# Nine projection chunks computed from seven half-size products each, in a two-layer decoder step

## The edit

A chunk X W (512x1024 by 1024x512) is cut into halves along each of its three sizes. Seven products of half-size blocks (256 x 512 by 512 x 256) replace the eight. Their operands are blocks, or sums of blocks that VectorE writes: four of X for each of the four weight matrices (`x_sum`), four of W for each chunk (`w_sum`). Results are summed in PSUM banks, and then by copies on ScalarE and additions on VectorE. Nine chunks take this form: 1, 2, 4, 8, 9, 11, 12, 16 and 17. VectorE's page loop is written out, with additions between its pages. The 128-column turns of the prompt's compressed keys use bank 7 in place of bank 5. Some stores and loads wait for the new sums, and the row gate of layer 0 (`rows_gate`) stands after the attention.

```diff
+            HC = CH // 2
+            FAST = {1: (1, "in0"), 2: (0, "in0"), 4: (0, "in0"), 8: (0, "out0"), 9: (1, "out0"), 11: (1, "in1"), 12: (0, "in1"), 16: (1, "out1"), 17: (0, "out1")}
+            FAST_NO = {n: c for c, n in enumerate(FAST)}
...
+            def x_part(stage, r, j):
+                lo = r * HC
+                if stage == "in0":
+                    return xnT[:, 4 * j:4 * j + 4, lo:lo + HC]
+                if stage == "out0":
+                    at = (RQ, SG)[j] * HW + lo
+                    return z[:, 0:NHP, at:at + HC]
+                if stage == "in1":
+                    return xn1[:, 2 * j:2 * j + 2, :, lo:lo + HC]
+                return z[:, 2 * j:2 * j + 2, GATE:BG].rearrange("p s (k n) -> p s k n", k=2)[:, :, :, lo:lo + HC]
...
+            def w_part(n, j, c):
+                return wring[:, FAST[n][0], j * KT // 2:(j + 1) * KT // 2, c * HC:(c + 1) * HC]
...
+                def product(bank, x, w, first, sem_):
+                    for m in range(2):
+                        for k in range(KT // 2):
+                            mm = pe.matmul(ps[:, bank, m * HC:(m + 1) * HC], x(k)[:, m * P:(m + 1) * P], w[:, k],
+                                           start=(first and m == 0 and k == 0), stop=(k == KT // 2 - 1), skip_group_check=True)
+                    mm.then_inc(sem_, 1)
+                def fast_project(n, then, first=True, last=True):
+                    slot, stage = FAST[n]
+                    after_fast = n - 1 in FAST
+                    def part(r, j):
+                        a = x_part(stage, r, j)
+                        return lambda k: a[:, k // 2, k % 2] if stage in ("in1", "out1") else a[:, k]
+                    def total(name):
+                        a = x_sums(stage, name)
+                        return lambda k: a[:, k]
+                    if first:
+                        pe.wait_ge(*w_loaded_at(n))
+                        if after_fast:
+                            pe.wait_ge(*free_at(n - 1, "p7"))
+                            pe.wait_ge(*added_at(n - 1, "p7"))
+                        else:
+                            pe.wait_ge(bank_free, 5 * n + 1)
+                        product(0, part(0, 0), w_part(n, 0, 0), True, mm_done)
+                        then.get("p1", lambda: None)()
+                    if not last:
+                        return
+                    pe.wait_ge(*added_at(n - 1, "p2")) if after_fast else pe.wait_ge(bank_free, 5 * n + 3)
+                    product(2, part(0, 1), w_part(n, 1, 0), True, mm_added)
+                    then.get("p2", lambda: None)()
+                    pe.wait_ge(*added_at(n - 1, "p3")) if after_fast else pe.wait_ge(bank_free, 5 * n + 2)
+                    pe.wait_ge(*x_sum_at(stage, "s1"))
+                    pe.wait_ge(*w_sum_at(n, "t1"))
+                    product(1, total("s1"), w_sums(n, "t1"), True, mm_done)
+                    then.get("p5", lambda: None)()
+                    pe.wait_ge(*x_sum_at(stage, "s2"))
+                    pe.wait_ge(*w_sum_at(n, "t2"))
+                    pe.wait_ge(*free_at(n, "p1"))
+                    product(0, total("s2"), w_sums(n, "t2"), False, mm_done)
+                    then.get("p6", lambda: None)()
+                    pe.wait_ge(*x_sum_at(stage, "s4"))
+                    pe.wait_ge(*free_at(n, "p5"))
+                    product(1, total("s4"), w_part(n, 1, 1), False, mm_added)
+                    then.get("p3", lambda: None)()
+                    pe.wait_ge(*x_sum_at(stage, "s3"))
+                    pe.wait_ge(*w_sum_at(n, "t3"))
+                    pe.wait_ge(*free_at(n, "p6"))
+                    product(0, total("s3"), w_sums(n, "t3"), False, mm_done)
+                    then.get("p7", lambda: None)()
+                    pe.wait_ge(*added_at(n - 1, "p4")) if after_fast else pe.wait_ge(bank_free, 5 * n + 4)
+                    pe.wait_ge(*w_sum_at(n, "t4"))
+                    product(3, part(1, 1), w_sums(n, "t4"), True, mm_added)
+                    then.get("p4", lambda: None)()
                 def project(n, slot, turned, before, width=CH, lhs=by_token, turned_out=False):
 
-
-
+                    if n in FAST:
+                        fast_project(n, {})
+                        project_rows(n, slot, turned, before, width)
+                        return
+                    if n - 1 in FAST:
+                        pe.wait_ge(*free_at(n - 1, "p7"))
+                        pe.wait_ge(*added_at(n - 1, "p4"))
...
+                pe.wait_ge(mix_T, NT)
+                fast_project(NCHUNK0, {}, last=False)
                 values(NSTEP - 1)
-                out0_tile(1, range(KT - 1))
                 pe.wait_ge(sb_mixed, NHP)
-                for t in range(2):
-                    out0_tile(t, range(KT - 1, KT))
...
+                fast_project(NCHUNK0, {"p5": sum_rows, "p3": turn_rows}, first=False)
                 project_rows(NCHUNK0, 0, mix_T, 0)
-                pe.wait_ge(w_loaded[1], 16 * 5)
-                for t in range(NT):
-                    project_tile(NCHUNK0 + 1, 1, t, mix_T, 0, lhs=mixed0)
-                    if t:
-                        turn_x(1, t - 1)
+                fast_project(NCHUNK0 + 1, {"p4": lambda: turn_x(1, 0)})
                 project_rows(NCHUNK0 + 1, 1, mix_T, 0)
+                turn_x(1, 1)
...
+                    if n in FAST:
+                        fast_project(n, {("p2", "p6", "p7", "p4")[t]: partial(between, 4 * c + t) for t in range(NT)})
+                        project_rows(n, slot, xnT_ready, 5, lhs=normed1_rows)
...
+                pe.wait_ge(n_p, 2 * NUNIT)
+                fast_project(16, {"p1": lambda: pe.wait_ge(n_mix, HN // 2), "p4": turn_rows1})
+                project_rows(16, 1, rows_T, -NT)
+                fast_project(17, {"p7": lambda: project_rows(17, 0, rows_T, -NT)})
...
+                def copy_part(n, name):
+                    bank, r, c = {"p1": (0, 0, 0), "p5": (1, 1, 1), "p6": (0, 0, 1), "p7": (0, 1, 0)}[name]
+                    act.wait_ge(*done_at(n, name))
+                    nc.scalar.activation(part_out(n, r, c), bank_part(bank), ACT.Copy).then_inc(bank_free, 1)
...
+                def x_sum(stage, name):
+                    shaped = two_by_two if stage in ("in1", "out1") else (lambda a: a)
+                    if name in ("s2", "s4"):
+                        dve.wait_ge(*x_sum_at(stage, {"s2": "s1", "s4": "s2"}[name]))
+                    out = shaped(x_sums(stage, name))
+                    if name == "s1":
+                        add = TT(out, x_part(stage, 1, 0), x_part(stage, 1, 1), ALU.add)
+                    elif name == "s2":
+                        add = TT(out, shaped(x_sums(stage, "s1")), x_part(stage, 0, 0), ALU.subtract)
+                    elif name == "s4":
+                        add = TT(out, x_part(stage, 0, 1), shaped(x_sums(stage, "s2")), ALU.subtract)
+                    else:
+                        add = TT(out, x_part(stage, 0, 0), x_part(stage, 1, 0), ALU.subtract)
+                    add.then_inc(sum_x, 1)
+                def w_sum(n, name):
+                    dve.wait_ge(*w_loaded_at(n))
+                    if n - 1 in FAST:
+                        dve.wait_ge(*{"t1": done_at(n - 1, "p5"), "t2": done_at(n - 1, "p6"), "t3": done_at(n - 1, "p7"),
+                                      "t4": summed_at(n - 1, "p4")}[name])
+                    if name in ("t2", "t4"):
+                        dve.wait_ge(*w_sum_at(n, {"t2": "t1", "t4": "t2"}[name]))
+                    a, b = {"t1": (w_part(n, 0, 1), w_part(n, 0, 0)), "t2": (w_part(n, 1, 1), w_sums(n, "t1")),
+                            "t3": (w_part(n, 1, 1), w_part(n, 0, 1)), "t4": (w_part(n, 1, 0), w_sums(n, "t2"))}[name]
+                    TT(w_sums(n, name), a, b, ALU.subtract).then_inc(sum_w, 1)
+                def add_part(n, name):
+                    bank, r, c, first = {"p2": (2, 0, 0, "p1"), "p3": (1, 0, 1, "p6"), "p7": (0, 1, 1, "p5"), "p4": (3, 1, 0, "p7")}[name]
+                    dve.wait_ge(*(done_at(n, name) if name == "p7" else summed_at(n, name)))
+                    dve.wait_ge(*free_at(n, first))
+                    dve.wait_ge(*free_at(n, "p7")) if name == "p7" else None
+                    TT(part_out(n, r, c), part_out(n, r, c), bank_part(bank), ALU.add).then_inc(added, 1)
+                def residual_part(n, name):
+                    bank, r, c = {"p1": (0, 0, 0), "p5": (1, 1, 1), "p6": (0, 0, 1), "p7": (0, 1, 0)}[name]
+                    dve.wait_ge(*done_at(n, name))
+                    TT(part_out(n, r, c), part_out(n, r, c), bank_part(bank), ALU.add).then_inc(bank_free, 1)
+                dve.wait_ge(xnT_ready, 5)
+                for name in ("s1", "s2", "s4", "s3"):
+                    x_sum("in0", name)
+                for name in ("t1", "t2", "t3", "t4"):
+                    w_sum(SK, name)
                 dve.wait_ge(s_aux, 16)
                 head_norm(SQ, "gain_sq")
```

(225 more changed lines are left out.)

153 lines of the change are left out of this document (87 added, 66 removed).

## The computation

```python
def _layer0(x, ...):
    z = _rmsnorm(x, norm_g) @ w_in                  # 1024 x 4096: eight sections of 512
    rq, rk, rv, rg, sq, sk, sv, sg = jnp.split(z, 8, axis=-1)
    ...                                             # retention on rq, rk, rv; attention on sq, sk, sv
    mix = jnp.concatenate([o_ret * silu(rg), o_sb * silu(sg)], axis=-1)
    return x + mix @ w_out, ...                     # 1024 x 1024

def _layer1(x, ...):
    z = _rmsnorm(x, norm_g) @ w_in                  # 1024 x 2864
    ...                                             # compressed, selected and window attention
    return x + (o * silu(gate)) @ w_out, ...        # 1024 x 1024
```

## Baseline

| | us |
|---|---|
| median of 3 runs | 929.88 (926.53 to 931.58) |
| the profiled execution | 932.3, its span 930.6 |
| TensorE busy | 886.5 (95%) |
| VectorE busy | 518.4 (56%) |
| ScalarE busy | 292.0 (31%) |
| GpSimd busy | 248.5 (27%) |
| chain that ended last, TensorE | 78% |
| chain that ended last, VectorE | 11% |

### Its profile

How to read it: one execution, slowest core, us unless ns; L and a number is a source line. 1 busy time by engine, 2 the same in 40 slices (tenths; PEclk the granted TensorE clock), 3 DMA queues, 4 the chain that set the end, 5 groups by cost and what they waited for, 6 DMA issues and landing times.

```text
span 930.6 us, 15472 instructions
## 1 busy us (share of the span) xinstructions
PE 886.5 (95%) x4968; PEld 469.1 (50%) x4968; DVE 518.4 (56%) x1073; ACT 292.0 (31%) x717; POOL 248.5 (27%) x353
## 2 busy tenths in 40 slices
PE   8999999999989999999999989898999998888998
PEld 5444444444455554445555665456554544444444
DVE  1147777779545655112345383925677775688211
ACT  6101111013265550032001111424556564655000
POOL 0000232210034430330434342000344355457000
PEclk9999999999999999999999999998999997999999
DMA  9332665676345567742324233030122234032301
GB/s 350 103 151 103 227 210 174 231 278 136 91 134 163 159 197 284 229 145 91 120 68 146 75 109 90 12 91 12 49 62 61 70 96 131 1 93 81 110 29 46
DMA packets 82230, 116.54 MB, mean 125 GB/s; under 512 B 21006, under 2 KB 45790, under 8 KB 81838
## 3 DMA queue, kind: packets, MB, share of 16 engines
q1 hardware_dynamic: 61824, 78.87, 25.8%
q0 software_dynamic: 10688, 28.36, 10.0%
q10 hardware_dynamic: 9648, 8.41, 2.8%
HBM read 107.65 MB, written 11.36 MB: 128 GB/s over the span
## 4 chain that ended last, share of the span: by engine, by line
PE 78%; DVE 11%; ACT 5%; issue 3%; POOL 1%; DMA 1%; POOLq 1%; SPq 0%; ACTq 0%; DVEq 0%
PE ps L754 27%; PE ps L1014 11%; PE ps L1318 6%; PE ps L763 4%; PE ps L1037 4%; PE ps L1020 3%; PE ps L954 3%; PE ps L1188 3%; PE ps L1199 2%; DVE arena L1886 2%; DVE work L2046 2%; PE ps L1076 2%; PE ps L902 1%; PE ps L1231 1%; DVE ps L2044 1%
## 5 line engine op out<-in xcount | busy, mean ns | idle before, releaser
L754 PE MATMUL ps<-wring,arena 128*128 128x512 f32 x448 | 195.3, 594 | 1.5 <-DMA wring<-w_in 1.5
L754 PEld LDWEIGHTS ps<-wring,arena 128*128 128x128 f32 x448 | 84.1, 190 | 104.0 <-issue 102.2
L693 POOL TENSOR_TENSOR z<-z,work 128x1024 f32<-128x1024 f32 (+1 forms) x64 | 80.2, 1255 | 155.8 <-DVE work L2054 155.5
L1014 PE MATMUL ps<-wring,z 128*128 128x512 f32 (+2 forms) x320 | 108.8, 496 | 0.0
L1886 DVE TENSOR_TENSOR arena<-ps,consts 64x256 f32<-64x256 f32 x136 | 57.4, 422 | 62.7 <-PE ps L1054 60.6
L1554 ACT ACTIVATE z<-ps,work 128x512 f32<-128x512 f32 (+3 forms) x128 | 66.4, 525 | 73.4 <-DVE work L2046 70.0
L1385 ACT ACTIVATE z<-ps 128x512 f32<-128x512 f32 (+1 forms) x64 | 27.4, 433 | 180.5 <-PE ps L754 147.5
L1014 PEld LDWEIGHTS ps<-wring,z 128*128 128x128 f32 x320 | 55.9, 194 | 44.5 <-issue 42.9
L368 POOL DMA_DIRECT2D arena<-cache_sb_k x64 | 34.4, 538 | 162.5 <-DVE work L1677 135.3
L1843 DVE TENSOR_TENSOR xres<-xres,ps 128x512 f32<-128x512 f32 (+1 forms) x32 | 15.5, 484 | 86.5 <-PE ps L1318 39.0
L2046 DVE TENSOR_REDUCE work<-ps 128x1 f32<-128x512 f32 (+3 forms) x128 | 56.8, 485 | 2.2
(11 more groups left out here) (331 smaller groups left out, 1239.8 us busy)
## 6 DMA issues: line engine op xcount, KB each, us to landing
wring<-w_in SPq DMA_DIRECT2D x12, 2048.0 KB, 10.1
arena<-cache_sb_k POOLq DMA_DIRECT2D x64, 256.0 KB, 3.0
arena<-cache_sb_v SPq DMA_DIRECT2D x64, 256.0 KB, 3.7
wring<-w_out SPq DMA_DIRECT2D x3, 2048.0 KB, 8.0
arena<-cache_sel_k SPq DMA_DIRECT2D x64, 64.0 KB, 1.8
consts<-aux SPq DMA_DIRECT2D x1, 2315.5 KB, 15.8
xres<-x_prompt SPq DMA_DIRECT2D x4, 512.0 KB, 9.6
wring<-w_in SPq DMA_DIRECT2D x2, 1024.0 KB, 8.7
```

What stands on the lines that cost most here:

```text
L693: nc.gpsimd.tensor_tensor(P_u(n), P_u(n), bc(coef(n).unsqueeze(2), [P, 2, (NT - n % NT) * P]), ALU.mult).then_inc(n_scaled, 1)
L754: mm = pe.matmul(ps[:, t, 0:width], stat, mov, start=(k == 0), stop=(k == KT - 1))
L1014: mm = pe.matmul(ps[:, bank, at:at + w], normed1(k, t), wring[:, slot, k, lo:lo + w], start=(k == 0), stop=(k == KT - 1))
```

## Expected

TensorE was taken to set the time in the nine changed chunks: 25 us saved, less 3.5 in the first stage and 6 in later ones, about 16 us. Forecast 914 us, 8 times in 10 between 904 and 925.

## On the chip

Run time went down by 2.7%.

The kernel takes 905.22 us (904.19 to 906.41) after 930.73 us: the ratio is 0.9734, with a 95% interval from 0.9700 to 0.9768, so 25.5 us less by the medians. The profiled execution has a span of 902.5 us after 930.6.

The account below looks back on a forecast made before the run.

Parts of the forecast that it names:

- The price of a pass: Nine changed chunks on TensorE: a 256-column pass costs 0.222 us, so each chunk takes 24.9 us, not 27.7; 25 us in all.
- VectorE's price: Sums on VectorE: 1.22 us per 128x1024 addition, about 7.5 us for each chunk and 5 us for each of four stages.
- The first stage: Page loop and rotations: VectorE arrives only about 2 us earlier, so TensorE keeps some 5 of its 8.4 us.
- The three later stages: Products wait on chains of values, sums, row gate and a half-matrix store: 1.5 to 2.5 us lost a stage.
- The strongest way to the other side: First and third stage: products wait on sums behind unrelated VectorE work, 4 us per changed chunk, 941 us; slower had 0.07.
- The page loop: VectorE's first stage: the change puts about 9 us into the loop and takes out 16 gaps of 0.68 us (11 us).

## Review

### Why the prediction came out right, and what it had wrong

The forecast was 914 us, between 904 and 925, faster; measured were 905.2, near the lower end. The main cause is the one forecast: nine chunks of seven half-size products cost TensorE less. In the profile a chunk stands in 24.37 us after 27.66, 3.29 us less, 29.6 us for nine. With the time cut into stages at the same events of both kernels, 18.8 us of that reach the end; taken against a kernel with only the other bank and the written-out page loop (926.4 us), the products are worth about 20 us. The forecast was 16 net. That it came so near is in part luck: a chunk's gain was set 4.6 us too low over the nine, and what the first stage gives back 4.1 us too low, and the two nearly cancel. What it missed on top is the PSUM bank.

The price of a pass. The step was: a pass over 256 columns costs 0.222 us, so a chunk gains 2.8 us. The mechanism held, the size was off: a chunk gained 3.29 us. The 0.222 was a group's busy time over its count, and such a union counts the tail of the last record of each run of records, which overlaps with what comes next: a run of 32 such records shows 7.17 us, and the next work starts 7.01 us after it. The same reading gave 0.452 us for 512 columns, where 64 records in 27.66 us are 0.432; there part of the excess is one tile at the lower clock (8.83 us in place of 7.13). From one chunk to another the records are 0.432 us (27.66 / 64) and 0.2176 us (24.37 / 112), so halving the columns costs only 2 x 0.2176 - 0.432 = 0.003 us. The Trainium skill, "TensorE: Matmul & The Clock Gate", section "Wait — 56ns, not 53.3ns?", gives about 2.5 ns as the fixed cost of a matmul at the full clock; the 3 ns of a record here are of that size; how many passes a record holds no run here shows.

VectorE's price. The step was: 1.22 us for each sum of 128x1024, four for each chunk and four for each stage, with four half-size additions about 7.5 us a chunk and 5 us a stage. It held: the sums took 1.22 to 1.23 us, and the additions out of PSUM 0.69 us. VectorE's busy time rose by 84 us, and the forecast's prices come to 87.5.

The first stage, chunks 0 to 7. The step was: VectorE, which ends its rotations of two sections just before TensorE turns them in chunk 7, arrives only about 2 us earlier, and TensorE keeps some 5 of what the three chunks save. VectorE came 2.8 us earlier. That TensorE would keep 5 us was wrong: the stage ended 2.3 us earlier, of 9.9. VectorE's arrival at the turns was priced, but not a wait in the middle: chunk 5 had to wait 4.54 us for the last addition of chunk 4, which stood in VectorE's order behind the 37th of its 64 pages; and the idle time took the clock to its lower level (granted 0.51), another 2.2 us. (The loop's waits for pages grew from 11.0 to 16.4 us, but ahead of that page only from 5.4 to 7.0.) With the last three additions of chunk 4 three to four pages earlier the wait went, TensorE now waited 3.26 us for the rotations, and 1.9 us came back; the stage then ended 4.2 us earlier than in the kernel before, near the 5 forecast. With VectorE also spared 9.5 us of rotation all 6.8 us came back (897.6 us against 903.0). Two bounds stood one behind the other, and only the second had been in the sum.

The three later stages (layer 0's output, layer 1's input and output). The step was a loss of 1.5 to 2.5 us in each on chains of sums, about 6 us in all. Measured were 3.2 us: the six chunks saved 19.7 us on TensorE, and 16.5 of it arrived (5.7, then 6.1 less 0.6 in the unchanged chunk 10 ahead, and 5.3). The waits between products were 0.6 and 0.8 us in layer 0's output and at most 0.24 us in layer 1's input. The end behind the last product grew, from 3.1 to 4.2 us: a half matrix is stored there, where eight rows were before.

The strongest way to the other side, 4 us of waiting in every changed chunk and 941 us, did not come: no product of seven waited over 0.8 us for VectorE. The one long wait fell on an unchanged chunk behind one.

The bank. The forecast had no term for the prompt's turns (transposes on TensorE) in another PSUM bank, and this is the step that failed by leaving out. In the kernel before, TensorE waited twice in chunks 13 to 15, 5.5 us in all, for VectorE to read bank 5, with VectorE busy on the queries' scaling; the trace of the kernel before holds that wait. With bank 7 those chunks, none of them changed, fell from 111.29 to 104.24 us. With the bank changed alone they took 104.26, with everything but the bank 109.74. In whole executions the bank gives 3.9 us alone (0.996 of the time before, 1.8 to 5.7 us), and the whole change is 3.4 us better with it than without by the ratios (0.9734 and 0.9771), within their intervals. That is the size of the idle time saved in the stage, 3.56 us in both pairs of traces; the rest of the stage's 7 us is busy time at a lower granted clock (0.97 before, 1.00 with bank 7), 3.5 us in one pair and 1.9 us in the other. In how many executions that part comes is open.

The page loop. Written out beside the bank it changed no time (926.4 against 925.9 us), although VectorE ended its rotations 11.3 us earlier: TensorE had waited for nothing there. Its worth should be the room that it gives the sums; the products were not run without it.

The sum of the profile: 29.6 on TensorE, less 7.6 in the first stage and 3.2 in the later ones, 7.05 in chunks 13 to 15, and 2.25 in the two attention stages, within what these differ by from trace to trace (103.3 to 105.7 us and 224.1 to 227.5): 28.1 us, from 930.6 to 902.5. The medians of whole executions differ by 25.5.

### What to carry to other kernels

Where TensorE stands back to back, seven half-size products in place of eight give nearly the whole eighth (3.29 of 3.46 us a chunk here), if another engine has room for the sums and each sum or addition stands in that engine's order before TensorE asks for it. Take the price of a pass from a long unbroken run, not from a group's busy time. And read every part of a change against the waits of its own stage: the smallest part, one bank number, gave about a seventh of the gain in whole executions, and a quarter in the profiled pair.

### What was not expected of the hardware

A wait on TensorE can cost more than itself. After 4.54 us idle the granted clock was 0.51 for 4.5 us (2.2 us lost), and after 3.26 us idle a tile took 8.83 us in place of 7.13. After 3.05 us idle ahead of the same tile it went either way: 7.03 us in the kernel before, 8.73 us in the changed one with bank 5. A tile of the unchanged chunk 10 went either way too, behind a wait of only 1.41 us. In the kernel before:

```profile
431.20 0.63 PE L739 MATMUL ps<-consts,work 8*128 8x8 f32 x8 [1.41 <-DVE z L1637]
431.76 8.83 PE L1014 MATMUL ps<-wring,z 128*128 128x512 f32 x16
```

With the bank alone changed, the same tile took 7.13 us after the same wait. After waits of 0.79 us nothing of the kind showed. The Trainium skill, "TensorE: Matmul & The Clock Gate", section "What's actually happening", tells of a default lower clock, 1.2 GHz, that activity releases to 2.4; the granted 0.51 and 1.00 here agree.

More weight loads, 112 for a chunk in place of 64 (PEld busy 550.7 us after 469.1), did not show in the pace: a load took 190 ns, under the 217.6 ns of a 256-column record.
